# First weights loaded in two halves with the third row tile between them, and a new order of the first blocks of two projections

**Profiler page.** The page is one execution under the profiler, slowest core; times in us unless marked ns, Lnnn a source line. Parts: engine busy times, 40 slices in busy tenths (PEclk is TensorE's granted clock), DMA queues, the critical chain, the costliest instruction groups (busy, mean ns, idle before and its releaser), DMA issues.

```text
span 1318.5 us, 28774 instructions; the slowest of 8 cores (1310.2 to 1318.5 us)
## 1 busy us (share of the span) xinstructions
PE 1231.7 (93%) x8691; PEld 676.6 (51%) x8854; DVE 620.7 (47%) x1607; ACT 601.7 (46%) x1110; POOL 233.2 (18%) x562
## 2 busy tenths in 40 slices
PE   2699999989999999898999999999999999999997
PEld 1345556545656556565655544555544444444443
DVE  1435534375654545665352355766633332433334
ACT  3657521256666666676676413546622222112111
POOL 0001000033322212432121102646500010000000
PEclk9889999999999999999999999999999999999999
DMA  7948162800020002101200213003040694443432
GB/s 161 218 139 208 48 114 55 159 14 18 17 49 14 14 9 55 26 14 29 50 2 1 47 36 76 12 3 66 2 128 1 107 149 160 156 164 128 162 127 96
DMA packets 38015, 99.96 MB, mean 76 GB/s; under 512 B 12528, under 2 KB 27248, under 8 KB 28144
## 3 DMA queue, kind: packets, MB, share of 16 engines
q0 software_dynamic: 10992, 36.93, 16.1%
q1 hardware_dynamic: 26880, 61.19, 13.7%
HBM read 118.26 MB, written 16.78 MB: 102 GB/s over the span
## 4 chain that ended last, share of the span: by engine, by line
PE 85%; DVE 6%; DMA 4%; issue 3%; ACT 1%; DVEq 0%; SPq 0%; POOL 0%; ACTq 0%; POOLq 0%
PE bk L888 28%; PE pvt L1040 17%; PE sc L888 17%; PE pvt L974 7%; PE sc L948 6%; PE sc L951 3%; PE bk L898 3%; DMA KV<-x 3%; DMA R<-w_big 1%; PE pvt L913 1%; PE pvt L1018 1%; DVE U L1341 1%; PE pvt L870 1%; DVE ta L1246 1%; DVE QYA L1341 1%
## 5 line engine op out<-in xcount | busy, mean ns | idle before, releaser
L888 PE MATMUL bk<-R,HT 128*128 128x512 bf16 (+1 forms) x1881 | 500.0, 366 | 16.8 <-DMA R<-w_big 6.1
L1182 ACT ACTIVATE px<-sc 128x512 bf16<-128x512 f32 (+4 forms) x576 | 284.6, 500 | 158.8 <-PE sc L951 69.9
L888 PEld LDWEIGHTS bk<-R,HT 128*128 128x128 bf16 x1952 | 179.7, 98 | 160.2 <-issue 28.6
L888 PE MATMUL sc<-R,HT 128*128 128x512 bf16 x841 | 194.6, 382 | 1.4 <-issue 0.2
L974 PE MATMUL pvt<-KV,px 128*128 128x129 bf16 x1648 | 182.9, 221 | 6.8 <-DVE U L1321 3.8
L974 PEld LDWEIGHTS pvt<-KV,px 128*128 128x128 bf16 x1648 | 130.2, 98 | 95.9 <-issue 16.0
L948 PE MATMUL sc<-QYA,KV 128*128 128x512 bf16 (+3 forms) x512 | 166.1, 325 | 3.3 <-ACT px L1182 2.6
L888 PEld LDWEIGHTS sc<-R,HT 128*128 128x128 bf16 x864 | 83.2, 99 | 91.9 <-issue 3.5
L845 POOL TENSOR_SCALAR_AFFINE_SELECT px<-px 128x128 bf16<-128x128 bf16 x256 | 77.9, 307 | 232.3 <-ACT px L1182 228.6
L1246 DVE TENSOR_TENSOR ta<-bk,rt 128x512 f32<-128x512 f32 (+2 forms) x80 | 44.6, 558 | 115.0 <-PE bk L888 106.5
L1040 PE MATMUL pvt<-HT,QYA 128*128 128x512 bf16 x377 | 90.0, 379 | 0.4
(11 more groups left out here) (161 smaller groups left out, 1438.7 us busy)
## 6 DMA issues: line engine op xcount, KB each, us to landing
R<-w_big POOLq DMA_DIRECT2D x20, 1024.0 KB, 13.2
KV<-x SPq DMA_DIRECT2D x19, 1024.0 KB, 6.9
R<-x SPq DMA_DIRECT2D x8, 1024.0 KB, 4.8
out<-KV SPq DMA_DIRECT2D x8, 1024.0 KB, 3.9
out<-R SPq DMA_DIRECT2D x7, 1024.0 KB, 3.8
rt<-ropeA SPq DMA_DIRECT2D x64, 96.0 KB, 2.6
HT<-w_out POOLq DMA_DIRECT2D x6, 1024.0 KB, 12.3
QYA<-x SPq DMA_DIRECT2D x5, 1024.0 KB, 7.0
```

What stands on the lines that cost most here:

```text
L888: i = e.matmul(p.BK[b.bank][:, 0:b.w], lhsT=p.HT[:, kc, b.tt * 128:(b.tt + 1) * 128], rhs=w_[:, kc, :], start=(kc == 0), stop=(kc == 15))
L1182: e.activation(out=p.PX[s.f % NPX][0:rows, s.lo:s.hi], in_=p.BK[s.f % 2][0:rows, s.lo:s.hi], func=ACTF.Exp, scale=1.0 / math.sqrt(128.0)). ...
```

**Timings so far.**

| what | value |
|---|---|
| time, median of 3 runs | 1320.69 us (1319.74 to 1320.89) |
| the profiled execution's own time | 1319.9 us |
| its span, slowest core (all cores) | 1318.5 us (1310.2 to 1318.5) |
| TensorE matmul busy | 1231.7 us (93% of the span) |
| VectorE, ScalarE, GpSimd busy | 620.7, 601.7, 233.2 us |
| chain that ended last | PE 85%, DVE 6%, DMA 4%, issue 3% |

**Reference program.**

```python
def reference(x, w_in, cmp_k_w1, ..., w_out, norm_g, final_g):
    h = _rmsnorm(x, norm_g[l])
    proj = h @ w_in[l]
    (qa, kca, vca, ksa, vsa, kwa, vwa, za, ga, qb, kb, vb, zb) = jnp.split(proj, offsets, axis=-1)
    qa = _rope(...)
    kc = _compress(_rope(kca), cmp_k_pos[l], cmp_k_w1[l], cmp_k_w2[l])
    vc = _compress(vca, cmp_v_pos[l], cmp_v_w1[l], cmp_v_w2[l])
    o_cmp, p_cmp = _compressed_attention(qa, kc, vc)
    o_sel = _selected_attention(qa, _rope(ksa), vsa, _select_blocks(p_cmp, S))
    o_win = _banded_attention(qa, _rope(kwa), vwa, WIN_A)
    o_a = gates[..., 0:1] * o_cmp + gates[..., 1:2] * o_sel + gates[..., 2:3] * o_win
    ...
    x = x + jnp.concatenate([y_a, y_b], axis=-1) @ w_out[l]
    return _rmsnorm(x, final_g)
```

**Modification.** The first weights still load in two halves, now with a semaphore for the first half. The third row tile is issued when the second one has landed; the second half of the weights and the fourth row tile are issued when the third row tile has landed; the fifth row tile and the rope tables 1 to 5 are issued when the second half has landed. TensorE begins the sums of tiles 0 and 1 with the first 8 of 16 matmuls each, and ends them later. The second projection's blocks 0 to 4 come behind the first projection's block 4, before its block 5, with the preparation of tile 6 between them. The counts on R0's semaphore fall by 16.

```diff
--- before.py
+++ after.py
@@ -433,28 +433,42 @@
     o = Order()
     for nm in ("w0", "w1"):
         o.add("load", nm)
-    o.add("xs", 0)
-    o.add("xm", 0)
-    o.add("prep", 0)
-    o.add("xs", 1)
-    o.add("xm", 1)
-    o.add("prep", 1)
-    o.add("xs", 2)
-    for t in range(NT):
-        if t + 2 < NT:
+
+    for t in range(3):
+        o.add("xs", t)
+        o.add("xm", t)
+        if t < 2:
+            o.add("prep", t)
+    first = [o.block(KC_KS_KW, t, BANKS[t]) for t in range(2)]
+    for b in first:
+        o.add("mm", b, 0, 8)
+    o.add("prep", 2)
+    o.add("xs", 3)
+    o.add("xm", 3)
+    o.add("mm", first[0], 8, 16)
+    o.add("prep", 3)
+    o.add("xs", 4)
+    o.add("mm", first[1], 8, 16)
+    o.held = first
+    o.rot = 2
+    for t in range(2, NT):
+        if t + 2 < NT and t != 5:
             o.add("xm", t + 2)
         o.dense(KC_KS_KW, t)
         if t + 3 < NT:
             o.add("xs", t + 3)
-        if t == 5:
-            for tt in range(6):
+        if t == 4:
+            for tt in range(5):
                 o.dense(VC_VS_VW, tt)
-        elif t > 5:
+                if tt == 1:
+                    o.add("prep", 6)
+                    o.add("xm", 7)
+        elif t > 4:
             o.dense(VC_VS_VW, t)
         if t == 6:
             o.add("load", "w2")
             o.add("load", "ga")
-        if t + 2 < NT:
+        if t + 2 < NT and t != 4:
             o.add("prep", t + 2)
     o.add("load", "w1k")
     o.add("load", "w1v")
@@ -643,7 +657,7 @@
     p.d_c1, p.d_c2, p.d_ov, p.d_fg, p.d_selc = sem("d_c1"), sem("d_c2"), sem("d_ov"), sem("d_fg"), sem("d_selc")
     p.d_esel = sem("d_esel")
     p.d_w = {R0: sem("d_wr0"), R1: sem("d_wr1"), QAW: sem("d_wqa")}
-    p.d_ga, p.d_w2 = sem("d_ga"), sem("d_w2")
+    p.d_ga, p.d_w2, p.d_w0a = sem("d_ga"), sem("d_w2"), sem("d_w0a")
     p.d_wo = [sem(f"d_wo{i}") for i in range(3)]
     p.d_out = [sem(f"d_out{i}") for i in range(4)]
 
@@ -686,19 +700,23 @@
     e.dma_start(out=p.XIN[0], in_=xv[0]).then_inc(p.d_x[0], 16)
     e.dma_start(out=p.XIN[1], in_=xv[1]).then_inc(p.d_x[1], 16)
     e.wait_ge(p.d_x[1], 16)
+    e.dma_start(out=p.XIN[2], in_=xv[2]).then_inc(p.d_x[2], 16)
     rope_table(0)
-
-    e.wait_ge(p.d_w[R0], 32)
-    e.dma_start(out=p.XIN[2], in_=xv[2]).then_inc(p.d_x[2], 16)
-    for r in range(1, NRT):
-        rope_table(r)
     ns = 0
     for it in ORDER.items:
         if it[0] == "xm":
             t = it[1] + 3
+            if t == 3:
+                e.wait_ge(p.d_x[2], 16)
+            elif t == 4:
+
+                e.wait_ge(p.d_w[R0], 16)
             if t < NT:
                 e.wait_ge(p.act_hb, t - 2)
                 e.dma_start(out=p.XIN[t % 3], in_=xv[t]).then_inc(p.d_x[t % 3], 16)
+            if t == 4:
+                for r in range(1, NRT):
+                    rope_table(r)
             if t == 9:
                 e.dma_start(out=p.ESINK[:], in_=p.sinks_d).then_inc(p.d_c2, 16)
                 for v in range(2):
@@ -796,7 +814,14 @@
             else:
                 before = {ZA0: QA1, QB0: KB_VB, QB1: ZA0, ZA1: QB0, ZB0: QB1, ZB1: ZA1}[bid]
                 e.wait_ge(p.pe_pm, blk_of(before, NT - 1).n + 1)
-            slab(space(bid), p.wb_d[bid], p.d_w[SPACE[bid]])
+            if nm == "w0":
+                dst = space(bid)
+                e.dma_start(out=dst[:, 0:8, :], in_=p.wb_d[bid][:, 0:8, :]).then_inc(p.d_w0a, 16)
+
+                e.wait_ge(p.d_x[2], 16)
+                e.dma_start(out=dst[:, 8:16, :], in_=p.wb_d[bid][:, 8:16, :]).then_inc(p.d_w[R0], 16)
+            else:
+                slab(space(bid), p.wb_d[bid], p.d_w[SPACE[bid]])
 
     m = 0
     for it in ORDER.items:
@@ -854,7 +879,8 @@
     if bid == GATES:
         return p.GAW[:], p.d_ga, 16
     w = WIDTH[bid]
-    return (p.SPACE[SPACE[bid]][:, 0:16 * w].rearrange("p (k c) -> p k c", k=16), p.d_w[SPACE[bid]], 32 * LANDED[bid])
+    return (p.SPACE[SPACE[bid]][:, 0:16 * w].rearrange("p (k c) -> p k c", k=16), p.d_w[SPACE[bid]],
+            32 * LANDED[bid] - (16 if SPACE[bid] == R0 else 0))
 
 
 def pe_program(p):
@@ -874,7 +900,9 @@
     def matmuls(b, k0, k1):
         w_, landed, count = w_of(p, b.bid)
         if k0 == 0:
-            if b.tt == 0:
+            if b.tt == 0 and b.bid == KC_KS_KW:
+                e.wait_ge(p.d_w0a, 16)
+            elif b.tt == 0:
                 e.wait_ge(landed, count)
             e.wait_ge(p.dve_ht, 2 * b.tt + 2)
             if b.prev is not None and not b.prev.own:
@@ -884,6 +912,8 @@
                 e.wait_ge(p.act_kt, b.kt0)
             if b.nbt0:
                 e.wait_ge(p.act_selb, b.nbt0)
+        if k0 == 8 and b.tt == 0 and b.bid == KC_KS_KW:
+            e.wait_ge(landed, count)
         for kc in range(k0, k1):
             i = e.matmul(p.BK[b.bank][:, 0:b.w], lhsT=p.HT[:, kc, b.tt * 128:(b.tt + 1) * 128], rhs=w_[:, kc, :],
                          start=(kc == 0), stop=(kc == 15))
@@ -901,7 +931,7 @@
 
     def hidden(v):
 
-        e.wait_ge(p.d_w[(R0, R1)[v]], 64)
+        e.wait_ge(p.d_w[(R0, R1)[v]], (48, 64)[v])
         e.wait_ge(p.act_kt, blk_of(VC_VS_VW, NT - 1).j + 1)
         e.wait_ge(p.pool_pos, 4)
         e.wait_ge(p.dve_ht, 32)
```

**Estimate beforehand.** TensorE was taken to bound the kernel, full from 68.62 us and starved by transfers before. Starting that stretch about 4 to 4.5 us earlier gave 1320.7 - 4.5, near 1316 us, range 1310 to 1320.5.

**Effect.** New time over old: 1.0023, so close to no change.

The kernel became slower: 1323.35 us, median of 15 runs, against 1320.69 us for the kernel before, also 15 runs. The ratio is 1.0023, 95% interval [1.0015, 1.003]. The profiled execution's own time is 1323.67 us, and its span 1322.3 us on its slowest core, core 0 (1312.5 to 1322.3 us over the cores). Matmul work is 1247.0 us in the page after and 1231.7 in the page before, but that is no cost of the change: the page before lists 8691 matmuls for 8854 weight loads, and the page after 8854 for 8854, so records are missing before.

What follows compares the result with a forecast made beforehand.

Steps and rivals of the forecast that it cites:

- Only the start of TensorE's full stretch, from which on it hardly waits, counts.: Only advancing TensorE's full stretch, from 68.62 us on, shortens the kernel; its start comes about 4 to 4.5 us earlier.
- The new limit is the landing of the second weights, not the early half-sums.: Before the full stretch, the second weights, in place only near 69 us, are the limit; early half-sums merely fill a wait.
- The second weights are issued at 41.5 us instead of 45.86.: First weights' second half lands at 35 us, the fifth row tile at 41.5, which lets the second weights be issued.
- They then take 22.6 to 23.5 us to land.: Sharing with three row tiles, the second weights take 22.6 to 23.5 us and land at 64 to 65 us.
- The strongest way to no gain: Transfer queues already full (share 0.97 in 62.50 to 70.20), second weights still at 69 or later, 1321 us; same: chance 0.27.

**Why the prediction was wrong.**

It forecast 1316 us and a gain of 4.5 us; the kernel took 1323.35 us, 2.7 us more than before. (The second weights are the slab of the second projection; row tiles and blocks count from 0.) The main cause of the loss: the new order makes TensorE wait for the second weights, and with the new loads these land about 3 us later than row tile 6 had released TensorE before (the cores lie in pairs, of which one is some us ahead; on the later ones the mean start is 71.5 us, against 68.1). Timed on one chip, the new loads with the old order took 1318.41 us (0.9985 of before), the new order with the old loads 1320.45 us (1.0000), and both together 1323.16 us (1.0022).

- *Only the start of TensorE's full stretch, from which on it hardly waits, counts.* Right. From that start to the end of the span it was 1249.9 us before, 1250.1 us after, and 1249.1 to 1251.5 us on the slowest core of nine other profiled runs.
- *The new limit is the landing of the second weights, not the early half-sums.* Right. On the slowest core TensorE does no work from 65.40 to 72.21 us and is released by that landing. The half-sums begin at 22.9 us, but the fifth block behind them ends at 65.2 us there, against 62.4 before.
- *The second weights are issued at 41.5 us instead of 45.86.* This step failed. They were issued at 45.94. I put the landing of the second half of the first weights at 35 us by adding two row tiles at 3.4 us each to 28.4, as if the queues stayed full. (3.4 us is what a row tile takes when rows alone move: 305 GB/s in 6 to 10 us before.) They did not: the next weights and the next rows were issued only when the third row tile had landed, and the transfer share was 0.16 in 22.90 to 26.00 us; after the weights landed it was 0.18 in 38.00 to 40.00. The half landed at 38.2 us and the fifth row tile took 7.1 us more. With the second half issued right behind the first, the idle stretches were gone, and the rest of the forecast held: the second weights were issued at 40.4 us, took 22.7 us, and TensorE's full stretch started at 64.1. The kernel then took 1316.76 us, but on another chip, where the kernel before took 1318.84 (ratio 0.9984): a gain of 2.1 us and not of 4.5.
- *They then take 22.6 to 23.5 us to land.* Too short: 25.3 us on the slowest core, against 22.6 before. As they were issued at the same time as before, this is the whole of their lateness against the kernel before; the idle stretches took away the earlier issue that was to outweigh it. Row tiles 5 and 6 were issued at 41.8 and 42.3 us, now both ahead of the second weights, where tile 6 had come behind them before (47.15 after 45.86). I counted the tiles and not their place. With row tile 7, and tile 8 behind it, held until the weights had landed, they took 19.8 us, and the kernel took 1316.73 us (0.9983 of before); a variant on the same chip with the change's loads and the old order took 23.6 us for them.
- *The strongest way to no gain: queues full, the same bytes, the weights at 69 us or later, time 1321.* The landing at 69 us or later came true (71.8), and so did the missing gain. The reason did not: the queues were not full throughout, and the time was 2.3 us above the 1321. Slower had been given a chance of 0.07.
- *What I did not weigh:* moving the blocks takes away a cover. In the old order TensorE has row tile 6 and block 5 to work on, from 65.80 to 73.06 us with the new loads, while the second weights land. The change trades a wait for row tile 6, which its loads bring no later, for a wait for weights that come later. (On one chip ScalarE begins on tile 6 at 59.5 us on the later cores with the new loads and the old order, and at 61.5 with the old loads and the new order; with the change itself, on the first chip, at 63.49 on the slowest core against 63.57 before.)

Left open: the gain of 0.15% with the new loads and the old order was not split between the loads and the early half-sums, which ran together. That tiles 5 and 6 ahead of the weights make up the rest of the 25.3 us was read from the issue times and not tried by itself. With the second half issued right behind the first, tile 6 came behind the weights again (40.67 after 40.40) and they took 22.7 us, which fits. But five rope tables of 96 KB moved too, from 28.6 us before to 38.7 us with the change, ahead of tiles 5 and 6, and no run splits the two. Why the whole change's second weights took 24.1 to 25.3 us on the slowest core, and 23.6 us with the same loads and the old order, is open as well.

**What to carry to other kernels.**

When a start-up is limited by transfers, follow each transfer from its issue to its landing, and count every "issue when the other has landed" as a stretch with no transfers where nothing else is queued; a sum of bytes over a full queue does not hold across such a wait. Before a consumer of a late load is moved forward, ask what work had been hiding that load, since two parts that are harmless apart (0.9985 and 1.0000) can cost 0.2% together.

**What was not expected of the hardware.**

- A wait of all queues for one landing leaves them nearly empty for 2 to 3 us: shares of 0.16 over 3.1 us and 0.18 over 2.0 us, next to 0.96 and more in stretches with work queued.
- One core of each pair gets its data several us earlier, and not always the same one: before, the second weights were issued at 45.51 us on core 0 and 40.23 us on core 1; core 4 was the early one of its pair before (start 61.43 us) and the late one after (71.61 us). The Trainium skill, "HBM Reference", section "Specifications (TRN2)", says that two cores share the bandwidth of a domain and that each gets about the same share when both stream. The traces here show unequal cores: in 14 to 20 us before, with transfer shares of 0.98 to 1.05 on all cores, the later core of each pair moved 135 to 147 GB/s and the earlier one 165 to 175. For this stretch, in which the first weights load (float32 read, bfloat16 written), the measurement decides.
- After a long wait TensorE's first block is slow. The second projection's first block took 5.72 us on the slowest core, and the blocks behind it 3.62 us; the granted clock was 0.81 in the wait, 0.63 in 72.20 to 78.00 and 1.00 from there to 100.00. In 38.00 to 40.00, behind a wait of 7.88 us, it was 0.50, the lower of its two levels (1.2 of 2.4 GHz). The cost of about 2 us was the same before the change (4.84 us for the block at 70.28, behind transposes that took 1.86 us instead of 1.05), so it is no part of the loss. The granted clock is not all of it: the first half-sum, 8 matmuls at 22.93 us, took 3.57 us at a granted clock of 1.00, and the cause of that is open.
